# Hybrid decoder layer on one core: VectorE's order around the samples' values, the conv branch gated in place and split by GpSimd, the samples' output three steps later

## What was changed

VectorE copies `kcBD` before the first two `x_lo`. Around the values it takes the reciprocal, then `PT` and `PTn`, then `cmp_out_evac(6)`, and only then the four products. ScalarE writes Silu in place into `yC`, and no longer makes the high parts; GpSimd does both halves of the split (four copies, four subtractions) from `yC` once `Pc` is turned; TensorE turns `Pc` after value 7 instead of value 3. ScalarE copies `PcT` after loading the table for Exp. The samples' output moves from steps 1 and 2 to steps 3 and 5 and from PR to the second bank of PS, with waits at the first output of query groups 0 and 1 that guard these banks. GpSimd waits for four `hL` (`s_hl`) before it splits block 21. Later readers of the conv halves wait for `s_cvl`.

```diff
@@ -309,6 +309,7 @@
         s_ym, s_yd, s_ypm, s_yp = sem("y_scaled_dve"), sem("y_dve"), sem("y_scaled_pool"), sem("y_pool")
         s_h2, s_hh, s_hl = sem("h_squared"), sem("h_hi"), sem("h_lo")
         s_warm = sem("table_loaded")
+        s_cvh, s_cvl = sem("conv_hi"), sem("conv_lo")
         s_hlf, s_evh, s_sqh, s_w18, s_x1 = (sem(n) for n in (
             "first_half_done", "half_evacuated", "half_squared", "second_mlp_block_split", "x_normed"))
         s_r18 = sem("second_mlp_block_loaded")
@@ -500,6 +501,13 @@
             gather(7)
             for b in range(4, NS):
                 value_load(b)
+            pool.wait_ge(s_w2m, 8)
+            pool.wait_ge(s_cT, 1)
+            for t in range(CT):
+                pool.wait_ge(s_ta, CT + 2 + t)
+                pool.tensor_copy(actH[t], yC[:, t, :]).then_inc(s_cvh, 1)
+                pool.wait_ge(s_cvh, t + 1)
+                pool.tensor_tensor(actL[t], yC[:, t, :], actH[t].bitcast(F32), ALU.subtract).then_inc(s_cvl, 1)
             for n, b in enumerate((15, 16, 17)):
                 pool.wait_ge(s_ahi, AHI_18 + 1 + n)
                 pool.wait_ge(s_grp, 20 + 2 * n)
@@ -512,6 +520,7 @@
                 .then_inc(s_split, 1)
             pool.wait_ge(s_nl, 3 * KT)
             split(20, 1, 16 * 9, 1, s_grp, 26)
+            pool.wait_ge(s_hl, 4)
             split(21, 0, 16 * 10, 2, s_grp, 28)
             split(22, 1, 16 * 10, 3, s_grp, 34)
             with pool.Fori(2, (N_BLOCKS - 19) // 2) as i:
@@ -772,18 +781,12 @@
             gelu(7)
             for t in range(CT):
                 act.wait_ge(s_tv, TV_NRM + t)
-                if t >= 2:
-                    act.wait_ge(s_tv, TV_NRM + CT + t - 2)
-                act.activation(sq[t % 2][:, :], yC[:, t, :], ACT.Silu, scale=vec[:, V_LG + t:V_LG + t + 1],
+                act.activation(yC[:, t, :], yC[:, t, :], ACT.Silu, scale=vec[:, V_LG + t:V_LG + t + 1],
                                bias=vec[:, V_LB + t:V_LB + t + 1]).then_inc(s_ta, 1)
-                act.wait_ge(s_ta, CT + 2 + 2 * t)
-                act.activation(actH[t], sq[t % 2][:, :], ACT.Copy).then_inc(s_ta, 1)
-                if t == 1:
-                    act.wait_ge(s_cT, 1)
-                    act.activation(PcT[:, :, :].rearrange("p c (i q) -> p i c q", i=QT),
-                                   PR[:, :, :].rearrange("p a (i c q) -> p (a i) c q", i=2, c=2), ACT.Copy)\
-                        .then_inc(s_cE, 1)
             load_table(ACT.Exp)
+            act.wait_ge(s_cT, 1)
+            act.activation(PcT[:, :, :].rearrange("p c (i q) -> p i c q", i=QT),
+                           PR[:, :, :].rearrange("p a (i c q) -> p (a i) c q", i=2, c=2), ACT.Copy).then_inc(s_cE, 1)
             act.wait_ge(s_dpv, NS)
             act.activation(od[:, :].rearrange("p (a b) -> p a b", a=2), PS[:, :, :], ACT.Copy).then_inc(s_dA, 1)
 
@@ -803,12 +806,12 @@
                         act.activation(Pb[s % 3][:, g, 0:(i + 1) * P], PZ[s % 2][:, g, 0:(i + 1) * P], ACT.Exp,
                                        bias=smx[:, 2 * s + g:2 * s + g + 1], accum_out=sms[:, 2 * s + g:2 * s + g + 1])\
                             .then_inc(s_ex, 1)
-                if s == 1:
+                if s == 3:
                     act.wait_ge(s_dP, DP_OT)
                     for g in range(G):
                         h = slice(g * HD, (g + 1) * HD)
                         act.activation(oH[h, :, TP:T],
-                                       PR[h, 0, 0:64].rearrange("p (b g r) -> p g r b", b=NS, g=G)[:, g], ACT.Copy)\
+                                       PS[h, 1, 0:64].rearrange("p (b g r) -> p g r b", b=NS, g=G)[:, g], ACT.Copy)\
                             .then_inc(s_dA, 1)
                 if s in (8, 16):
                     block_hi(13 if s == 8 else 14)
@@ -822,6 +825,7 @@
             load_table(ACT.Sqrt)
             act.wait_ge(s_cst2, 32)
             act.wait_ge(s_r18, 16)
+            act.wait_ge(s_cvl, CT)
             act.activation(w18h, raw18, ACT.Copy).then_inc(s_ahi, 1)
             for k in range(KT - 2):
                 act.wait_ge(s_grp, N_Z + k + 1)
@@ -1112,12 +1116,12 @@
                 dst = vcS[:, pr, :] if kv else kcS[:, pr * P:(pr + 1) * P]
                 dve.tensor_copy(dst, PS[:, 1, 256 + P * (u % 2):256 + P * (u % 2) + P]).then_inc(s_w2e, 1)
 
-            x_lo(0, 0)
-            x_lo(0, 1)
             dve.wait_ge(s_pm, 1)
             for g in range(G):
                 h = slice(g * HD, (g + 1) * HD)
                 dve.tensor_copy(kcBD[h, g * 32:(g + 1) * 32], PS[h, 0, g * 32:(g + 1) * 32]).then_inc(s_pme, 1)
+            x_lo(0, 0)
+            x_lo(0, 1)
             dve.wait_ge(s_pm, 2)
             for rr in range(2):
                 for g in range(G):
@@ -1283,15 +1287,15 @@
                 assert nv[0] == (DV_P if bi else DV_PS)
             x_lo(7, 2)
             x_lo(7, 3)
-            cmp_out_evac(6)
             dve.wait_ge(s_ta, CT + 1)
             tvi(dve.reciprocal(rb[:, :], rb[:, :]))
+            dve.wait_ge(s_dP, DP_PT)
+            v(dve.tensor_copy(PT[:, 512:832], PR[:, 1, 0:320]))
+            v(dve.tensor_copy(PTn[:, :], PS[0:8, 0, 0:128]))
+            cmp_out_evac(6)
             for t in range(CT):
                 tvi(dve.tensor_tensor(yC[:, t, :], yC[:, t, :], rb[:, :], ALU.mult), wait=False)
             assert tv[0] == TV_NRM - 1 + CT
-            dve.wait_ge(s_dP, DP_PT)
-            v(dve.tensor_copy(PT[:, 512:832], PR[:, 1, 0:320]))
-            v(dve.tensor_copy(PTn[:, :], PS[0:8, 0, 0:128]))
 
             dve.wait_ge(s_cX, 1)
             cv(dve.tensor_tensor(p4, p4, vis, ALU.mult))
@@ -1305,12 +1309,6 @@
             cv(dve.tensor_tensor(p3, p3, cinv.unsqueeze(2).broadcast_to([P, 32, 32]), ALU.mult))
             assert nc_[0] == PC_DONE
             cmp_out_evac(7)
-            for t in range(CT):
-                dve.wait_ge(s_ta, CT + 1 + 2 * (t + 1))
-                if t == 0:
-                    dve.wait_ge(s_cT, 1)
-                tvi(dve.tensor_tensor(actL[t], sq[t % 2][:, :], actH[t].bitcast(F32), ALU.subtract), wait=False)
-
             for s in range(N_PAIRS + 1):
                 if s < N_PAIRS:
                     r, br, i = PAIRS[s]
@@ -1331,12 +1329,12 @@
                         dve.tensor_scalar(Pb[u % 3][:, g, 0:(i + 1) * P], Pb[u % 3][:, g, 0:(i + 1) * P],
                                           smr[:, 2 * u + g:2 * u + g + 1], gtok[:, i, gc:gc + 1], ALU.mult, ALU.mult)\
                             .then_inc(s_pn, 1)
-                if s == 2:
+                if s == 5:
                     dve.wait_ge(s_dA, DA_OH)
                     for g in range(G):
                         h = slice(g * HD, (g + 1) * HD)
                         v(dve.tensor_tensor(oL[h, :, TP:T],
-                                            PR[h, 0, 0:64].rearrange("p (b g r) -> p g r b", b=NS, g=G)[:, g],
+                                            PS[h, 1, 0:64].rearrange("p (b g r) -> p g r b", b=NS, g=G)[:, g],
                                             oH[h, :, TP:T].bitcast(F32), ALU.subtract))
                 if s in (10, 18):
                     block_lo(13 if s == 10 else 14)
@@ -1350,6 +1348,7 @@
                 .then_inc(s_ol, 1)
 
             dve.wait_ge(s_cst2, 32)
+            dve.wait_ge(s_cvl, CT)
             dve.wait_ge(s_ahi, AHI_18)
             dve.tensor_tensor(w18l, raw18, w18h.bitcast(F32), ALU.subtract).then_inc(s_w18, 1)
             for k in range(KT - 2):
@@ -1890,7 +1889,7 @@
                                    PT[:, c0 + b * 8:c0 + b * 8 + 32], rows, start=(n < 4), stop=(n >= len(chunks) - 4),
                                    skip_group_check=True)
                 mm.then_inc(s_dpv, 1)
-                if b == 3:
+                if b == 7:
                     pe.wait_ge(s_cV, PC_DONE)
                     for i in range(QT):
                         for rp in range(2):
@@ -1910,18 +1909,17 @@
                     for g in range(G):
                         pe.matmul(PZ[s % 2][:, g, i * P:(i + 1) * P], identb[:, :], maskb[:, :], start=True, stop=False,
                                   skip_group_check=True)
-                if s == 1:
+                if s == 3:
                     pe.wait_ge(s_dA, DA_OD)
-                    pe.wait_ge(s_cE, 1)
                     for bi in range(2):
-                        pe.matmul(PR[:, 0, 0:64], vtok[0:8, bi, QT, :], PTn[0:8, bi * 64:(bi + 1) * 64],
+                        pe.matmul(PS[:, 1, 0:64], vtok[0:8, bi, QT, :], PTn[0:8, bi * 64:(bi + 1) * 64],
                                   start=(bi == 0), stop=False, skip_group_check=True)
                     for b in range(NS):
-                        mm = pe.matmul(PR[:, 0, b * 8:(b + 1) * 8], od[:, b * P:(b + 1) * P], osel[:, :],
+                        mm = pe.matmul(PS[:, 1, b * 8:(b + 1) * 8], od[:, b * P:(b + 1) * P], osel[:, :],
                                        start=False, stop=True, skip_group_check=True)
```

(8 more changed lines are left out.)

## The computation

```python
z = rms_norm(x) @ w_in                  # conv inputs, queries, 3 x (K, V), gates
u = z_a * sigmoid(z_g)                  # conv branch, 512 channels
conv_y = silu(layer_norm(dwconv31(u)))  # norm over the channels of a token
kc, vc = compress(k_cmp), compress(v_cmp)   # windows of 32 rows through a small MLP with gelu
o = gate_c * attend(q, kc, vc) + gate_s * attend(q, selected blocks) + gate_w * attend(q, window)
mix = concat(conv_y, o) @ w_out
h = x + rms_norm(mix)
y = h + rms_norm(square(relu(rms_norm(h) @ w_up)) @ w_down)
```

## Baseline

| | us |
|---|---|
| median of 3 runs (lowest, highest) | 804.09 (802.91, 806.75) |
| the profiled execution | 807.05 |
| its span, first to last instruction | 805.2 |
| mean granted clock of TensorE | 0.97 |

### Profiler output for the unedited kernel

How to read it: one execution, slowest core, us unless ns; L and a number is a source line. 1 busy time by engine, 2 the same in 40 slices (tenths; PEclk the granted TensorE clock), 3 DMA queues, 4 the chain that set the end, 5 groups by cost and what they waited for, 6 DMA issues and landing times.

```text
span 805.2 us, 14994 instructions
## 1 busy us (share of the span) xinstructions
PE 762.6 (95%) x6243; PEld 707.4 (88%) x6243; DVE 477.6 (59%) x717; ACT 253.6 (31%) x461; POOL 308.5 (38%) x122
## 2 busy tenths in 40 slices
PE   8999999999996898899999899999999999999993
PEld 7999999887895555558999899999999999999993
DVE  5999988488767377872268633550005767642336
ACT  6412432133564477673243322210001121201021
POOL 1100000023301000000344367786677778766774
PEclk9999999699998799999999999999999999999997
DMA  8531422156622961100232212143222321332103
GB/s 347 203 116 53 146 93 79 53 171 210 222 92 76 317 17 54 53 1 2 105 106 107 103 53 104 59 176 130 104 72 85 106 87 69 105 105 100 56 1 106
DMA packets 25042, 85.51 MB, mean 106 GB/s; under 512 B 7216, under 2 KB 12896, under 8 KB 17760
## 3 DMA queue, kind: packets, MB, share of 16 engines
q1 hardware_dynamic: 17760, 62.13, 23.7%
q0 software_dynamic: 3456, 16.78, 6.2%
q10 hardware_dynamic: 3776, 5.89, 2.0%
HBM read 80.51 MB, written 8.47 MB: 110 GB/s over the span
## 4 chain that ended last, share of the span: by engine, by line
PE 85%; DVE 7%; ACT 3%; issue 3%; DMA 1%; SPq 0%; DVEq 0%; ACTq 0%
PE PA L1511 27%; PE PB L1511 27%; PE PB L1833 5%; DVE smx L1318 2%; PE PR L1932 2%; PE PR L1685 2%; PE PB L1522 1%; PE PA L1522 1%; PE PB L1944 1%; PE PS L1706 1%; DVE hL L1413 1%; DMA wraw<-wblk_dram 1%; PE PA L1670 1%; PE PR L1612 1%; PE PS L1952 1%
## 5 line engine op out<-in xcount | busy, mean ns | idle before, releaser
L431 POOL TENSOR_TENSOR wH<-wraw,zero 128x2048 fp32r<-128x2048 f32 x29 | 105.4, 3633 | 114.8 <-PE PB L1511 95.6
L434 POOL TENSOR_TENSOR wL<-wraw,wH 128x2048 fp32r<-128x2048 f32 x29 | 139.6, 4813 | 2.3
L1413 DVE TENSOR_TENSOR hL<-h,hH 128x520 f32 (+1 forms) x32 | 70.0, 2193 | 46.5 <-ACT hH L872 46.5
L870 ACT ACTIVATE h<-rl 128x520 f32<-128x520 f32 x32 | 20.4, 639 | 213.5 <-DVE rl L1408 205.8
L988 DVE SCALAR_TENSOR_TENSOR yC<-uP,vec,yC 128x512 f32<-128x512 f32 (+1 forms) x135 | 84.3, 683 | 0.1
L1511 PE MATMUL PA<-hL,wH 128*128 128x260 f32 x240 | 67.7, 282 | 0.0
L1511 PE MATMUL PB<-hL,wH 128*128 128x260 f32 x240 | 67.7, 282 | 0.0
L1511 PE MATMUL PA<-hH,wL 128*128 128x260 f32 x240 | 67.7, 282 | 0.0
L1511 PE MATMUL PA<-hH,wH 128*128 128x260 f32 x240 | 67.7, 282 | 0.0
L1511 PE MATMUL PB<-hH,wL 128*128 128x260 f32 x240 | 67.7, 282 | 0.0
L1511 PE MATMUL PB<-hH,wH 128*128 128x260 f32 x240 | 67.7, 282 | 0.0
(11 more groups left out here) (517 smaller groups left out, 2331.6 us busy)
## 6 DMA issues: line engine op xcount, KB each, us to landing
wraw<-wblk_dram SPq DMA_DIRECT2D x46, 1024.0 KB, 4.8
xT<-x_fm_dram SPq DMA_DIRECT2D x4, 520.0 KB, 5.1
xT<-x_fm_dram SPq DMA_DIRECT2D x1, 2080.0 KB, 12.9
y_fm_dram<-xT SPq DMA_DIRECT2D x8, 260.0 KB
rkw<-cwk_dram SPq DMA_DIRECT2D x8, 256.0 KB, 2.8
s_win_dram<-cwk_dram ACTq DMA_DIRECT2D x1, 2044.0 KB
s_win_dram<-cwv_dram ACTq DMA_DIRECT2D x1, 2044.0 KB
p_rows_dram<-ktok ACTq DMA_DIRECT2D x4, 256.0 KB, 2.8
```

Of the source, the lines that this page charges most:

```text
L431: pool.tensor_tensor(wH[1 - s][:, :], wraw[s][:, :], zero[:, :].broadcast_to([P, BW]), ALU.add)\
L434: pool.tensor_tensor(wL[1 - s][:, :], wraw[s][:, :], wH[1 - s][:, :].bitcast(F32), ALU.subtract)\
L870: act.activation(h2[c % 2][:, :], rl[c % 2][:, :], ACT.Square).then_inc(s_h2, 1)
L1413: dve.tensor_tensor(lo, h2[c % 2][:, :], hi.bitcast(F32), ALU.subtract).then_inc(s_hl, 1)
```

## On the chip

The kernel now needs 2.4% less time.

The changed kernel took **785.64 us** (median; 784.30 to 787.62) against 805.42 us (802.91 to 807.13) for the kernel before on the same chip (the three runs of above and a fourth): a ratio of 0.9756, 95% interval 0.9729 to 0.9783, 2.4% faster. In a second set it took 786.61 us against 807.29, ratio 0.9752 (0.9736 to 0.9768). The profiled execution took 784.3 us with a span of 782.5 us, where the one before had 805.2.

A forecast was written before the change was run, and what follows sets the result against it. TensorE, busy 762.6 of 805.2 us, was taken as the bound, so only its idle or half-clock time pays. 7.0 + 6.6 + 3.8 - 0.5 - 3.0 + 4.3 = 18.2 us off the 804.09 median gave 785.9; range 779 to 796.

The forecast's parts named there:

- the first place: Start of the compression: 32 matmuls wait 1.68 us for kcBD, then 13.7 us run at half clock.
- the fourth: The MLP: hL's subtractions are held beside GpSimd; TensorE waits 2.51 us and its next group takes 7.51 us.
- kcBD, 7.0 us: Compression's start: copy 1.2 us earlier and clock staying full, together 7.0 us; bounds 1.2 and 8.1 us.
- the rival with the clock falling again: Clock falls at the compression's start, the samples' values or both: 791.7 without the first gain, 795.3 without both; chance 0.30.
- Values, 6.6 us: Samples' values: they start earlier, value 4 waits 2.1 us, the attention's first mask moves from 267.87 to 261.2, 6.6 us.
- Samples' output, 3.8 us less 0.5: First attention steps: 10.2 us where 14.0 passed, 3.8 us gained; 0.5 us lost to small copies in full steps.
- The hold, 3 us lost: First attention steps: GpSimd's splits hold VectorE's short operations, costing 3 us of a possible 0 to 10.5 us.
- The bound of 10.5 us: First attention steps: eight GpSimd operations of 1.32 us, at most 10.5 us; the full-hold rival gave 793.4, chance 0.08.
- GpSimd's wait, 4.3 us: MLP: with hL's subtractions free, 2.51 us of waiting and 1.76 us of slow group go, 4.3 us.
- The signs named: L1858 waits under 0.6 us, values start promptly, step 3's maximum comes 14 us earlier, the MLP group takes 5.75 us.
- sites 1 and 3: Site 1: kcBD at the compression's start, 7.0 us; site 3: samples' output in the first attention steps, 3.8 us less 0.5.
- site 2: Samples' values: PT and PTn copied ahead of the products, cmp_out_evac(6) behind the reciprocal; 6.6 us.

The follow-up runs named there:

- filled wait: Kernel before, nothing moved, with 13 extra TensorE matmuls of 64 columns where it waits 1.68 us for kcBD; mean span 802.0 us, ratio 0.9983.
- kcBD first: Kernel before with kcBD's two copies ahead of the first two subtractions, nothing else of the change; mean span 799.0 us, ratio 0.9956.
- wait for hL alone: Kernel before with GpSimd waiting for four of hL's subtractions ahead of block 21, nothing else; mean span 798.6 us, ratio 0.9937.
- samples early: Kernel after with the samples' output at the attention's second step again, in its new bank; mean span 786.6 us, ratio to before 0.9777.
- split late: Kernel after with GpSimd's eight conv-branch operations begun only when twelve attention steps are normalised; mean span 786.9 us, ratio to before 0.9801.
- copy 6 ahead: Kernel after with cmp_out_evac(6) ahead of the reciprocal again, PT and PTn still ahead of the products; mean span 789.0 us, ratio to before 0.9815.

## Looking back

### Why the prediction was right, point by point

The forecast of 786.0 for the median met 785.64, and faster it was. The sum behind it was 18.2 us against 19.2 us of mean span, and it split much as the runs do: 9.2 us at full clock and 10.0 us of clock were measured, where its terms had some 7 us and 11 us (5.8 at the first place, 3.6 at the values, 1.8 at the fourth). At full clock the parts that were run singly, 1.5, 2.6 and 0.7 us, leave 4.4 of the 9.2 us to the values, whose two halves undone give 2.0 and 1.4. The 22.7 us between the two profiled spans say more than the change is worth: the one before lay 1.4 us above the mean of its kernel, the one after 2.1 us below.

- *kcBD, 7.0 us.* The mechanism and both parts stand in the traces: 1.2 us of move (1.5 measured), the half clock gone. Over the runs it is 4.5 us: the step that failed is that the whole 13.7 us of the earlier trace rows could be counted as won. What took the rest is not shown; in the trace of the filled wait half clock came back at 363 us. If that is the way of it, the rival with the clock falling again was right in kind, though not at the place it named.
- *Values, 6.6 us.* The first mask moved 6.5 us beside the 7.15 us brought along; value 4's pause was forecast as 2.1 us and measured 2.22, and the clock did not fall behind it. What the prediction had no row for is the division: at full clock copy 6's place is worth 2.0 us and PT's 1.4, each undone alone. It also did not see that value 7's load, which lands at 251.4, leaves at most 0.7 us to be won behind value 4's pause.
- *Samples' output, 3.8 us less 0.5.* Mis-sized: 2.0 us when undone, 0.7 of it at full clock and neither clear of noise. The 14.0 us from the first mask to step 3's maximum were read from one trace with 10.2 us of half clock in it. Three other kernels have the same code there. Between the maxima of steps 0 and 3, kcBD first and the wait for hL alone took 10.35 us each (262.15 to 272.50 and 268.83 to 279.18), with 6.8 us of half clock; the filled wait took 12.98 us with 10.2 us, as the trace of before did with 13.04. So the row holds one of two outcomes, and the longer one.
- *The hold, 3 us lost.* The step that failed. VectorE was held as forecast, 2.0 us in the first two pairs, but it costs nothing there: step 0's held probabilities were ready 1.7 us before TensorE came for them. The samples' output, put into the same steps by the same change, is the work that covers it. I had priced the hold by its length, less about 1 us of slack a step, and not asked what TensorE has to do before it needs the held values. Where that work is away, the runs show 0.4 us (samples early) and 0.9 us (split late). The bound of 10.5 us was too long as well: the eight operations take 7.75 us, since the four copies take 0.62 us each. The Trainium skill, page SBUF — State Buffer, section SBUF: two separate sides, has the shared port pair as a lock for a whole instruction against VectorE's 2-port modes; the trace agrees (0.60 us alone, 1.55 us beside an operation of 1.28 us, and no hold on the maxima that read PSUM). A rule about an instruction's length is not yet a cost.
- *GpSimd's wait, 4.3 us.* 4.3 us in the trace, 5.0 over the runs; block 21 was not late.
- *The signs named.* L1857 started behind 0.46 us, the values within 0.3 us of the compression's end with a pause ahead of value 4, and the fourth place's group took 5.75 us; no TENSOR_SCALAR behind the second step was held. Step 3's maximum came 18.9 us earlier where 14 had been named (16.9 in the second trace).

The missing loss of 3 us offset what sites 1 and 3 fell short, 2.5 and 1.3 us, so the sum was better than its terms: that it came so close is luck. The terms were not run in every combination: site 2's two halves together, and sites 1 and 4 undone in the kernel after, were not tried, and neither the conv branch's move to GpSimd nor Pc's later turn was run alone.

### What to carry over

Split a saving into what it is worth at full clock and what it brings in clock, and judge the second by the mean over many runs: one trace shows one outcome, and half clock that is removed at one place can reappear elsewhere. A hold or a wait is priced by what the waiting engine's consumer is doing at that moment, not by its length: TensorE had 2.4 us of samples' matmuls to do, so VectorE's 2 us cost nothing, and where that work was elsewhere the hold reached TensorE. And a short copy that waits for another engine blocks all that is queued behind it: work that is ready goes ahead of it.

### What the runs showed of the hardware that was not expected

One program, run after run, is granted a different mean clock: 0.968 to 0.981 in the 41 runs of before (and over the same range in the 19 of them on one chip), 0.985 to 0.990 in the 9 of after, with 8.7 and 3.3 us between the shortest and longest span. Filling a 1.68 us wait with matmuls whose result is overwritten kept TensorE at 2.4 GHz for the following 14 us, where without them 13.7 us ran at 1.2 GHz (32 matmuls of 3.74 us for 6.65). A wait of 2.22 us ahead of value 4 was followed by full clock in both traces of the kernel after, one of 3.10 us ahead of the values by 3.4 us of half clock (copy 6 ahead), so the length of one wait does not decide alone. A TENSOR_SCALAR of two columns is held as well as one of 256: 0.52 us and up to 1.07 us beside GpSimd, 0.16 alone.
